# Gated recurrence: exponents two steps ahead of the pair products, weighing first on VectorE, nearest levels on GpSimd in the first pass

## The diff under test

TensorE does the pair products two steps behind the exponents instead of one, and the outputs three behind. VectorE weighs step s-1 ahead of masking step s-2. `EX`, `ZQ` and `AM` get one more buffer, `ON` as well. In the first (forward) pass the two additions of the nearest levels go to GpSimd, behind its `sources` of two steps later; in the backward pass they stay on VectorE. The next pair products wait for the first two operations of `mask`, as before. The copies and normalisation of the outputs move by one step.

```diff
-        EX = m.sb(f"hg_EX{rev}", [P, 3, 6, P])
+        EX = m.sb(f"hg_EX{rev}", [P, 4, 6, P])
...
-        ZQ, ZK = m.sb(f"hg_ZQ{rev}", [P, 3, 2, P]), m.sb(f"hg_ZK{rev}", [P, 2, P])
+        ZQ, ZK = m.sb(f"hg_ZQ{rev}", [P, 4, 2, P]), m.sb(f"hg_ZK{rev}", [P, 2, P])
...
-        KEEP, AM = m.sb(f"hg_keep{rev}", [P, NEAR]), m.sb(f"hg_AM{rev}", [P, 2, NEAR])
+        KEEP, AM = m.sb(f"hg_keep{rev}", [P, NEAR]), m.sb(f"hg_AM{rev}", [P, 2, 2, NEAR])
...
-        RO = 4
+        RO = 5
...
-        MIX, END = 9, NS + 10
+        MIX, END = 11, NS + 10
+
+        def near_level(eng, n, l):
+
+            h = P >> (l + 1)
+            into = AS[:, n % 2].rearrange("p j (b w h) -> p w j b h", w=2, h=h)[:, reader]
+            return eng.tensor_tensor(into, into, AM[:, n % 2, :, P + 64 * (l - 2):P + 64 * (l - 1)].rearrange("p j (b h) -> p j b h", h=h), ALU.add)
...
+                def near_levels(n):
+                    for l in (2, 3):
+                        if l == 2:
+                            pool.wait_ge(s_am, 2 * n + 2)
+                        else:
+                            pool.wait_ge(s_near, n + 1)
+                        near_level(nc.gpsimd, n, l).then_inc(s_near if l == 2 else s_as, 1)
+
                 for s in range(END):
                     if s < NS:
                         sources(s)
-                    if rev and s % 2 == 0 and 0 <= (s - 6) // 2 < T:
-                        normalize((s - 6) // 2)
+                    if not rev and 0 <= s - 2 < NS:
+                        near_levels(s - 2)
+                    if rev and s % 2 == 1 and 0 <= (s - 7) // 2 < T:
+                        normalize((s - 7) // 2)
...
                     if n == 0:
                         pe.wait_ge(s_zero, 1)
                     else:
-                        pe.wait_ge(s_am, 3 * n - 1)
+                        pe.wait_ge(s_am, 2 * n)
...
-                    if 0 <= s - 1 < NS:
-                        pairs(s - 1)
                     if 0 <= s - 2 < NS:
-                        outputs(s - 2)
+                        pairs(s - 2)
+                    if 0 <= s - 3 < NS:
+                        outputs(s - 3)
...
-                    if n >= 3:
-                        act.wait_ge(s_w, n - 2)
-                        act.wait_ge(s_st, n - 2)
+                    if n >= 4:
+                        act.wait_ge(s_w, n - 3)
+                        act.wait_ge(s_st, n - 3)
...
                 def mask(n):
                     dve.wait_ge(s_a, n + 1)
-                    nc.vector.tensor_tensor(AM[:, :, :], pA[:, :, 0:NEAR], KEEP[:, :].unsqueeze(1).to_broadcast([P, 2, NEAR]), ALU.mult).then_inc(s_am, 1)
+                    if n >= 2:
+                        dve.wait_ge(s_as, n - 1)
+                    am = AM[:, n % 2]
+                    nc.vector.tensor_tensor(am, pA[:, :, 0:NEAR], KEEP[:, :].unsqueeze(1).to_broadcast([P, 2, NEAR]), ALU.mult).then_inc(s_am, 1)
                     if n >= 2:
                         dve.wait_ge(s_o, n - 1)
-                    dve.wait_ge(s_am, 3 * n + 1)
-                    nc.vector.tensor_tensor(AS[:, n % 2], pA[:, :, FAR], AM[:, :, 0:P], ALU.add).then_inc(s_am, 1)
-                    for l in (2, 3):
...
+                    dve.wait_ge(s_am, 2 * n + 1)
+                    nc.vector.tensor_tensor(AS[:, n % 2], pA[:, :, FAR], am[:, :, 0:P], ALU.add).then_inc(s_am, 1)
+                    if rev:
+                        for l in (2, 3):
...
+                            near_level(nc.vector, n, l).then_inc(s_near if l == 2 else s_as, 1)
...
                 for s in range(END):
+                    if 0 <= s - 1 < NS:
+                        weigh(s - 1)
+                    if 0 <= s - 2 < NS:
+                        mask(s - 2)
                     if s % 2 == 0 and s // 2 + 1 < T:
                         low_part(s // 2 + 1)
-                    if 0 <= s - 1 < NS:
-                        mask(s - 1)
-                    if s < NS:
-                        weigh(s)
-                    if 0 <= s - 2 < NS:
-                        update(s - 2)
...
+                    if 0 <= s - 3 < NS:
+                        update(s - 3)
```

More of the change, by code:

```diff
@@ L989, in hg_pass @@
         s_w, s_k, s_a, s_am, s_as, s_o, s_u, s_st, s_oev = map(sem, ("w", "k", "a", "am", "as", "o", "u", "st", "oev"))
+        s_near = sem("near")
         s_sq, s_ss, s_var, s_rs, s_n1, s_n2, s_f, s_fe, s_fin = map(sem, ("sq", "ss", "var", "rs", "n1", "n2", "f", "fe", "fin"))
@@ L1041, in sources @@
                     for l in range(4):
-                        nc.gpsimd.tensor_tensor(half(Z[:, b, l, :], l, source), half(EX[:, n % 3, 1 + l, :], l, source),
+                        nc.gpsimd.tensor_tensor(half(Z[:, b, l, :], l, source), half(EX[:, n % 4, 1 + l, :], l, source),
                                                 half(k, l, source), ALU.mult)
@@ L1122, in pairs @@
                         r = slice(64 * j, 64 * j + 64)
-                        last = nc.tensor.matmul(pA[:, j, 0:P], ZK[r, n % 2, :], ZQ[r, n % 3, 1, :], start=True, stop=True,
+                        last = nc.tensor.matmul(pA[:, j, 0:P], ZK[r, n % 2, :], ZQ[r, n % 4, 1, :], start=True, stop=True,
                                                 skip_group_check=True)
@@ L1139, in outputs @@
                         pe.wait_ge(s_oev, i)
-                    nc.tensor.matmul(pO[:, hp * P:(hp + 1) * P], ZQ[:, n % 3, 0, :], state[:, hp, :], start=True, stop=False,
+                    nc.tensor.matmul(pO[:, hp * P:(hp + 1) * P], ZQ[:, n % 4, 0, :], state[:, hp, :], start=True, stop=False,
                                      skip_group_check=True)
@@ L1189, in exps @@
                 def exps(n):
-                    i, b, e = n // 2, n % 2, n % 3
+                    i, b, e = n // 2, n % 2, n % 4
                     act.wait_ge(s_x2, n + 1)
@@ L1225, in _ @@
                         exps(s)
-                    if not rev and s % 2 == 1 and 0 <= (s - 3) // 2 < T:
-                        i = (s - 3) // 2
+                    if not rev and s % 2 == 0 and 0 <= (s - 4) // 2 < T:
+                        i = (s - 4) // 2
                         act.wait_ge(s_o, 2 * i + 2)
                         nc.scalar.activation(o_fwd[:, order[i], :], pO[:, 0:HG_W], ACT.Copy).then_inc(s_oev, 1)
-                    if rev and s % 2 == 0 and 0 <= (s - 4) // 2 < T:
-                        squares((s - 4) // 2)
+                    if rev and s % 2 == 1 and 0 <= (s - 5) // 2 < T:
+                        squares((s - 5) // 2)
             @block.vector
@@ L1244, in weigh @@
                         dve.wait_ge(s_a, n - 1)
-                    if n >= 3:
-                        dve.wait_ge(s_o, n - 2)
+                    if n >= 4:
+                        dve.wait_ge(s_o, n - 3)
                     q = QK[:, i % 2, 0, hp, :]
                     for l in range(4):
-                        nc.vector.tensor_tensor(half(Z[:, b, l, :], l, reader), half(EX[:, n % 3, 1 + l, :], l, reader),
+                        nc.vector.tensor_tensor(half(Z[:, b, l, :], l, reader), half(EX[:, n % 4, 1 + l, :], l, reader),
                                                 half(q, l, reader), ALU.mult)
-                    nc.vector.tensor_tensor(ZQ[:, n % 3, :, :], EX[:, n % 3, 0:6:5, :], q.unsqueeze(1).to_broadcast([P, 2, P]),
+                    nc.vector.tensor_tensor(ZQ[:, n % 4, :, :], EX[:, n % 4, 0:6:5, :], q.unsqueeze(1).to_broadcast([P, 2, P]),
                                             ALU.mult).then_inc(s_w, 1)
@@ L1255, in mask @@
                     dve.wait_ge(s_a, n + 1)
-                    nc.vector.tensor_tensor(AM[:, :, :], pA[:, :, 0:NEAR], KEEP[:, :].unsqueeze(1).to_broadcast([P, 2, NEAR]), ALU.mult).then_inc(s_am, 1)
+                    if n >= 2:
+                        dve.wait_ge(s_as, n - 1)
+                    am = AM[:, n % 2]
+                    nc.vector.tensor_tensor(am, pA[:, :, 0:NEAR], KEEP[:, :].unsqueeze(1).to_broadcast([P, 2, NEAR]), ALU.mult).then_inc(s_am, 1)
                     if n >= 2:
                         dve.wait_ge(s_o, n - 1)
-                    dve.wait_ge(s_am, 3 * n + 1)
-                    nc.vector.tensor_tensor(AS[:, n % 2], pA[:, :, FAR], AM[:, :, 0:P], ALU.add).then_inc(s_am, 1)
-                    for l in (2, 3):
[L1262 to L1266, removed]
+                    dve.wait_ge(s_am, 2 * n + 1)
+                    nc.vector.tensor_tensor(AS[:, n % 2], pA[:, :, FAR], am[:, :, 0:P], ALU.add).then_inc(s_am, 1)
+                    if rev:
+                        for l in (2, 3):
+                            if l == 2:
+                                dve.wait_ge(s_am, 2 * n + 2)
+                            else:
+                                dve.wait_ge(s_near, n + 1)
+                            near_level(nc.vector, n, l).then_inc(s_near if l == 2 else s_as, 1)
                 def update(n):
@@ L1274, in update @@
```

(18 more changed lines are left out.)

## The computation

```python
def _hgrn_chunk_scan(q, k, v, log_f, s0):
    def step(S, inp):
        qc, kc, vc, lf = inp
        b = jnp.cumsum(lf, axis=1)
        diff = b[:, :, None] - b[:, None, :]
        decay = jnp.exp(jnp.where(causal, diff, -jnp.inf))
        a = jnp.einsum('bthk,bshk,btshk->bhts', qc, kc, decay)
        o = (jnp.einsum('bhts,bshv->bthv', a, vc)
             + jnp.einsum('bthk,bhkv->bthv', qc * jnp.exp(b), S))
        b_last = b[:, -1]
        S_new = (jnp.exp(b_last)[..., None] * S
                 + jnp.einsum('bshk,bshv->bhkv', kc * jnp.exp(b_last[:, None] - b), vc))
        return S_new, o
...
    o_f, s_f = _hgrn_chunk_scan(q, k_f, v, lf_f, s0_f)
    o_b, s_b = _hgrn_chunk_scan(q[:, ::-1], k_b[:, ::-1], v[:, ::-1], lf_b[:, ::-1], s0_b)
    o_hg = rms_norm(o_f + o_b[:, ::-1], hg_norm_l.reshape(HG_HEADS, HG_DV))
```

## Where the time went without the edit

| what | value |
|---|---|
| device time, median of 3 runs | 3303.94 us (3299.63 to 3311.29) |
| the profiled execution: its time, its span | 3295.98 us, 3294.3 us |
| mean granted TensorE clock (share of full speed) | 0.917 |
| busy over the span: PE, DVE, ACT, POOL | 86%, 56%, 37%, 23% |
| level additions of the recurrence (`hg_AS`, L1265), first to last start | 1077.6 to 1431.0 us |

### Profiler output for the unedited kernel

The page is one execution under the profiler, slowest core; times in us unless marked ns, Lnnn a source line. Parts: engine busy times, 40 slices in busy tenths (PEclk is TensorE's granted clock), DMA queues, the critical chain, the costliest instruction groups (busy, mean ns, idle before and its releaser), DMA issues. The chain is left out here.

```text
span 3294.3 us, 53217 instructions
## 1 busy us (share of the span) xinstructions
PE 2848.3 (86%) x20047; PEld 2524.1 (77%) x20047; DVE 1833.4 (56%) x3831; ACT 1208.4 (37%) x2126; POOL 748.5 (23%) x1203
## 2 busy tenths in 40 slices
PE   6999999869997887859994289999999999999980
PEld 2888888747775666748883289999999999999970
DVE  6665433235553666754545766666666666566635
ACT  4522143215555333323330044444444444444422
POOL 4243000036552434630000001111111111111111
PEclk8999999979998887879995589999999999999995
DMA  7377522458884202123333255555555555565528
GB/s 292 98 242 231 193 77 98 155 130 188 197 194 116 77 33 84 65 90 120 105 112 122 70 188 181 181 180 186 187 187 185 180 180 180 182 188 187 188 54 338
DMA packets 325566, 514.00 MB, mean 156 GB/s; under 512 B 57818, under 2 KB 215650, under 8 KB 323842
## 3 DMA queue, kind: packets, MB, share of 16 engines
q1 hardware_dynamic: 293042, 410.18, 39.4%
q0 software_dynamic: 20256, 67.65, 7.6%
q10 hardware_dynamic: 12096, 33.94, 2.7%
HBM read 404.96 MB, written 122.52 MB: 160 GB/s over the span
## 5 line engine op out<-in xcount | busy, mean ns | idle before, releaser
L2696 DVE TENSOR_TENSOR ex_wlow<-ex_w,ex_whigh 128x2048 fp32r<-128x2048 f32 x192 | 440.1, 2293 | 158.9 <-ACT ex_whigh L2636 158.8
L2636 ACT ACTIVATE ex_whigh<-ex_w 128x2048 fp32r<-128x2048 f32 x192 | 366.9, 1911 | 253.1 <-DMA ex_w<-in_w_up 141.7
L2516 POOL DMA_INDIRECT ff_rows<-ex_YR,ex_sel_out x32 | 82.3, 2571 | 1079.6 <-DVE ex_YC L2688 1074.8
L2524 PE MATMUL ex_Y<-ex_hs_high,ex_whigh 128*128 128x272 f32 x1024 | 302.2, 295 | 17.1 <-DVE ex_hs_low L2712 17.1
L2524 PE MATMUL ex_G<-ex_xs_high,ex_whigh 128*128 128x272 f32 x1024 | 301.0, 294 | 2.3 <-DVE ex_xs_low L2680 2.3
L2526 PE MATMUL ex_G<-ex_xs_high,ex_wlow 128*128 128x272 f32 x1024 | 297.3, 290 | 0.0
L2524 PE MATMUL ex_U<-ex_xs_high,ex_whigh 128*128 128x272 f32 x1024 | 296.7, 290 | 0.0
L2526 PE MATMUL ex_U<-ex_xs_high,ex_wlow 128*128 128x272 f32 x1024 | 296.5, 290 | 0.0
L2526 PE MATMUL ex_Y<-ex_hs_high,ex_wlow 128*128 128x272 f32 x1024 | 296.3, 289 | 0.0
L2525 PE MATMUL ex_G<-ex_xs_low,ex_whigh 128*128 128x272 f32 x1024 | 295.3, 288 | 0.0
L2525 PE MATMUL ex_U<-ex_xs_low,ex_whigh 128*128 128x272 f32 x1024 | 294.8, 288 | 0.0
(11 more groups left out here) (386 smaller groups left out, 7392.7 us busy)
## 6 DMA issues: line engine op xcount, KB each, us to landing
ex_w<-in_w_gate SPq DMA_DIRECT2D x64, 1024.0 KB, 5.3
ex_w<-in_w_up SPq DMA_DIRECT2D x64, 1024.0 KB, 7.7
ex_w<-in_w_down SPq DMA_DIRECT2D x64, 1024.0 KB, 7.0
hg_rows<-hg_pool_rows SPq DMA_DIRECT2D x68, 256.0 KB, 2.9
hp_w<-in_ada_w SPq DMA_DIRECT2D x64, 256.0 KB, 3.5
at_k_high<-key_parts SPq DMA_DIRECT2D x64, 256.0 KB, 4.2
hg_pool_rows<-hp_res ACTq DMA_DIRECT2D x34, 384.0 KB, 2.5
hp_w<-in_w_in SPq DMA_DIRECT2D x48, 256.0 KB, 2.9
```

The costliest lines, as they stand in the source:

```text
L2516: pool.indirect_dma_start(ff_d, bass.IndirectOffsetOnAxis(ap=sel_out[0:n, i:i + 1], axis=0), src, None, compute_op=ALU.add).then_inc(s_sc, 16)
L2524: nc.tensor.matmul(out, wh, xh, start=start, stop=False)
L2636: nc.scalar.activation(h, v, ACT.Copy).then_inc(s_high, 1)
L2696: nc.vector.tensor_tensor(l, v, h, ALU.subtract).then_inc(s_low, 1)
```

## Forecast, written ahead of the run

The prediction took the handover between TensorE and VectorE to bound both passes, then each engine's own sum. Gains of 34 x 0.9 + 34 x 0.65 = 53 us, less 8 us depth, gave 45 us: 3260 us, between 3240 and 3288.

## Timing with the edit

The edit saved 0.7% of the run time.

The changed kernel takes 3278.62 us (median of 5 runs, 3276.09 to 3286.95) against 3301.32 us before (median of 5, 3299.63 to 3311.29): a ratio of 0.993, 95% interval 0.991 to 0.9951. It is faster by 22.7 us, half of the 45 us that were forecast.

A forecast was written before the change was run, and what follows sets the result against it.

The forecast's parts named there:

- The loop: Both recurrence passes: mask waits for pair products, next products for weighing behind that mask (78.7 and 81.2 us); weighing ahead cuts this.
- The second pass: Second recurrence pass: VectorE bounds at 3.9 us plus gaps, about 4.25 us a step, gaining 34 x 0.65 us.
- The first pass: First recurrence pass: VectorE loses two additions, TensorE bounds at about 4.1 us a step, gaining 34 x 0.9 us.
- fit in GpSimd's idle time: First pass: the two nearest-level additions, 0.76 us a pair, fit on GpSimd, 19.5 us busy in 50.
- slower side: GpSimd's queued additions hold up outputs: 5.4 us a first-pass step, no second-pass gain, about 3325 us; chance of slower 0.05.
- TensorE's bound: First pass: TensorE's own work sets the new step at about 4.1 us, with dips of the clock.
- The depth: Both passes: one more step of depth in each costs 8 us, taken off the gain.
- the sum of 45 us: Both passes: 34 x 0.9 + 34 x 0.65 = 53 us, less 8 us for depth, gives 45 us.

## Looking back

### Why the prediction was half right

The main cause of the outcome: the second pass gained 24.6 us (164.0 to 139.4), once VectorE weighed ahead of masking, and the first gained nothing (165.5 to 169.8 us), because the two additions of the nearest levels, moved to GpSimd there, came too late. The change put the outputs one step further behind and gave EX, ZQ, AM and ON one more buffer for it, but `KH`, which is also read by the outputs, kept two. GpSimd's `sources` begins with writing `KH`, so in the first pass it now waited, tile after tile (15 times, 67.4 us in all), for the outputs of the step that TensorE was just doing, and the additions stood in line behind it. With a third `KH` buffer and nothing else changed the first pass took 127.7 us and the kernel 3242.14 us, 36 us less than the changed kernel; with the additions back on VectorE instead, 125.2 us and 3238.68 us. So it took both, two `KH` buffers and the additions behind them, to lose the first pass's gain.

- **The loop.** The prediction said that mask, weighing and pair products hand over to each other, and that weighing ahead of its products cuts this loop. Right: TensorE's waits for `ZQ` fell from 81.2 to 5.4 us. Putting only VectorE's order back (mask, then weigh), with the greater lead kept, made the second pass 185.4 us and the kernel 3327.67 us.
- **The second pass.** Forecast was VectorE's own sum plus gaps, 4.25 us a step, and 22 us of gain. Right: 139.4 us over 33 intervals is 4.22 us, VectorE was busy 46.6 us of 50, and the pass gained 24.6 us.
- **The first pass.** Here the prediction failed, in one step: that the additions "fit in GpSimd's idle time", 31 us of gain. They fit by busy time, 28 us of 50 after the change. They did not come in time: state products, `KH`, Z, ZK and additions run one after another from 1151.12 to 1155.36 us in the turn that was read, and TensorE stood idle for 1.83 us at their end. The pass lost 4.3 us. For its slower side the prediction had named additions that hold up the outputs; they did, at 5.15 us a step (169.8 over 33) where 5.4 was priced, while the second pass gained all the same. What it had not named is what the queue itself waited for, the `KH` buffer.
- **TensorE's bound.** The first pass's new step, 4.1 us, was taken from TensorE's busy time at a granted clock of about 0.8. That was too long: with the wait shortened or gone the steps took 3.87 us (third buffer) and 3.79 us (additions on VectorE), at a granted clock of 1.00 in the window from 1150 to 1200 us.
- **The depth.** 8 us were taken off for one more step in each pass. Almost none of it shows: from the first transposes of the first pass to its first evacuation of `pA` it took 10.5 us before and 10.7 us after, from the last evacuation of the first pass to the first of the second it took 23.2 us before and 22.3 us after, and from the last of the second to the first matmul of the output projection 36.9 and 35.1 us.

So the sum of 45 us became 22.7 us in the timed runs (20.3 us in the two passes of the traces): the second pass nearly as forecast, the first pass some 35 us short (31 us of gain forecast, 4.3 us lost), and the 8 us for depth not spent. The last two errors cancel in part, so that 3278.62 us still lies between the predicted 3240 and 3288 us is in part luck.

### What to carry to other kernels

When a stage is moved a step later, go through every buffer that it reads and see who waits for it to come free: a ring that was just deep enough becomes a wait, here for `KH`, which kept its two buffers. Before work goes to an engine with idle time, look at what stands ahead of it in that engine's order and what that waits for; a share of busy time says nothing about when a result arrives. And a busy share read at a lowered clock is not the engine's need, as part of it goes away with the wait: TensorE was busy 138.2 us over the first pass of the kernel before and 113.8 us with the additions back on VectorE, for about as many matmuls (1274 and 1264 in the traces).

### What the runs showed of the hardware

The lower clock cost more than the shorter wait saved. In the changed kernel TensorE was granted 1.00 up to its idle time of 1.83 us and then 0.52, the level of 1.2 GHz, over the next 3.3 us, in the turn that was read. The same matmuls took 4.09 us there and 2.46 us in the run with the third `KH` buffer, where the idle time was 0.62 us and the clock stayed at 1.00: 1.63 us of the 2.84 us that a turn gained, against 1.21 us by which the wait became shorter. The kernel before shows the same: after 1.72 us of idle time (to 1153.35 us) the granted clock was 0.57 over the next 3.15 us, and after 0.84 us (to 1351.89 us) it was 1.00 over the next 3.87 us. The Trainium skill, "TensorE: Matmul & The Clock Gate", section "HAM oscillation — how this bites in real kernels", tells of loops in which a wait in every turn makes each turn start at the lower clock; the trace agrees in kind, with a wait for another engine in the place of one for a transfer, and a shorter one than in that example.

VectorE and GpSimd lengthened each other. In the changed kernel VectorE's four Z products took 1.04 us beside GpSimd's (from 1152.59 us) and 0.63 us with none of GpSimd's work beside them (from 1158.08 us). GpSimd's `KH` took 0.92 us there (the median of the first pass too), beside a VectorE subtraction with both inputs in SBUF (`hg_lf_low`, from 1151.66 us), and 0.73 us with the third buffer, where it ran beside VectorE's mask, which reads the accumulator `pA` and one input in SBUF. The Trainium skill, "SBUF — State Buffer", section "SBUF: two separate sides", says that a VectorE operation with two SBUF inputs and a GpSimd operation that reads SBUF exclude each other at a port that they share; the trace agrees in direction, with 0.63 against 1.04 us.
